# Expert weight loads of a mixture-of-experts encoder step: one transfer per matrix in place of two halves

### Which function is being tuned?

```python
def expert_block(args):
    xe, e = args
    gt = jnp.minimum(xe @ w_gate[e] + b_gate[e], SWIGLU_LIMIT)
    up = jnp.clip(xe @ w_up[e] + b_up[e], -SWIGLU_LIMIT, SWIGLU_LIMIT)
    h = gt * jax.nn.sigmoid(SWIGLU_ALPHA * gt) * (up + 1.0)
    return h @ w_down[e] + b_down[e]
...
# top-4 routing with softmax weights; the weighted expert outputs are added per token
xp = layer_norm(DN_ALPHA * xp + ff, ln2_g[l], ln2_b[l])
```

### Which lines change?

Each 4 MB matrix is loaded with one transfer. It has one semaphore for "landed", for which TensorE waits once, ahead of chunk 0, and one for "released", which TensorE raises after the last read of the whole matrix. The order of the loads, the buffers and the arithmetic are as before.

```diff
-        def load_halves(eng, buf, src, name, used=None, count=None):
-
-            step = src.shape[1] // 2
-            for h in range(2):
-                if used is not None:
-                    eng.wait_ge(sem(used[h]), count)
-                eng.dma_start(buf[:, 4 * h:4 * h + 4, :], src[:, step * h:step * h + step, :]).then_inc(sem(f"{name}_{h}"), 16)
+        def load_whole(eng, buf, src, name, used=None, count=None):
+
+            if used is not None:
+                eng.wait_ge(sem(used), count)
+            eng.dma_start(buf, src).then_inc(sem(name), 16)
...
-            load_halves(sp, WG[0], wg_v[0], "wg0")
+            load_whole(sp, WG[0], wg_v[0], "wg0")
...
-                    load_halves(sp, WG[par], weights(wg_v, e), f"wg{par}", ["gate_half", "gate_done"], used)
-                    load_halves(sp, WU[par], weights(wu_v, e), f"wu{par}", ["up_half", "up_done"], used)
-                    load_halves(sp, WD[par], weights(wd_v, e), f"wd{par}", ["down_half", "down_done"], used)
+                    load_whole(sp, WG[par], weights(wg_v, e), f"wg{par}", "gate_done", used)
+                    load_whole(sp, WU[par], weights(wu_v, e), f"wu{par}", "up_done", used)
+                    load_whole(sp, WD[par], weights(wd_v, e), f"wd{par}", "down_done", used)
...
-            def gate_or_up(bank, buf, loaded, count, which, half, done):
+            def gate_or_up(bank, buf, loaded, count, which, done):
 
                 for c in range(KC):
-                    if c % 4 == 0:
-                        pe.wait_ge(sem(f"{loaded}_{c // 4}"), count)
+                    if c == 0:
+                        pe.wait_ge(sem(loaded), count)
                     for q in range(Q):
                         ins = pe.matmul(PS[32 * q:32 * q + 32, bank, 0:256], xg[:, c % 2, c // 2, :],
                                         buf[:, c, 256 * q:256 * q + 256], start=(c == 0), stop=False)
-                    if c == KC // 2 - 1:
-                        ins.then_inc(sem(half), 1)
...
                         for ck in range(KC):
-                            if ck % 4 == 0:
-                                pe.wait_ge(sem(f"wd{par}_{ck // 4}"), q * 16 + 16)
+                            if ck == 0:
+                                pe.wait_ge(sem(f"wd{par}"), q * 16 + 16)
                             for n in range(Q):
                                 ins = pe.matmul(PS[32 * n:32 * n + 32, 2, 256:512], hT[:, ck % 2, ck // 2, :],
                                                 WD[par][:, ck, 256 * n:256 * n + 256], start=(ck == 0), stop=(ck == KC - 1))
-                            if ck == KC // 2 - 1:
-                                ins.then_inc(sem("down_half"), 1)
                         ins.then_inc(sem("down_done"), 1)
```

More of the change, by code:

```diff
@@ L321, in _ @@
             sp.wait_ge(sem("ktok_mm"), 6)
-            load_halves(sp, WU[0], wu_v[0], "wu0")
+            load_whole(sp, WU[0], wu_v[0], "wu0")
             sp.wait_ge(sem("mix_ready"), KC)
-            load_halves(sp, WD[0], wd_v[0], "wd0")
+            load_whole(sp, WD[0], wd_v[0], "wd0")
             sp.wait_ge(sem("out_mm"), 6)
-            load_halves(sp, WG[1], wg_v[1], "wg1")
+            load_whole(sp, WG[1], wg_v[1], "wg1")
             sp.wait_ge(sem("k_out"), 32)
-            load_halves(sp, WU[1], wu_v[1], "wu1")
+            load_whole(sp, WU[1], wu_v[1], "wu1")
             sp.wait_ge(sem("v_out"), 32)
             sp.wait_ge(sem("logit_mm"), 1)
-            load_halves(sp, WD[1], wd_v[1], "wd1")
+            load_whole(sp, WD[1], wd_v[1], "wd1")
             sp.wait_ge(sem("tables_done"), 1)
@@ L1274, in _ @@
                         pe.wait_ge(sem("scat_ready"), i + 1)
-                        gate_or_up(0, WG[par], f"wg{par}", q * 16 + 16, 0, "gate_half", "gate_done")
+                        gate_or_up(0, WG[par], f"wg{par}", q * 16 + 16, 0, "gate_done")
                         pe.wait_ge(sem("y_sb"), i + 1)
@@ L1278, in _ @@
                         pe.wait_ge(sem("h_ready"), i + 1)
-                        gate_or_up(1, WU[par], f"wu{par}", q * 16 + 16, 1, "up_half", "up_done")
+                        gate_or_up(1, WU[par], f"wu{par}", q * 16 + 16, 1, "up_done")
                         combine(i, 1)
```

### What did one profiled run look like?

How to read it: one execution, slowest core, us unless ns; L and a number is a source line. 1 busy time by engine, 2 the same in 40 slices (tenths; PEclk the granted TensorE clock), 3 DMA queues, 4 the chain that set the end, 5 groups by cost and what they waited for, 6 DMA issues and landing times.

```text
span 1498.6 us, 41568 instructions
## 1 busy us (share of the span) xinstructions
PE 1389.9 (93%) x17066; PEld 779.2 (52%) x17067; DVE 568.5 (38%) x1089; ACT 276.0 (18%) x576; POOL 112.0 (7%) x325
## 2 busy tenths in 40 slices
PE   7999999999996999999999999999998999779994
PEld 4777675476542555545545445454454544334542
DVE  1059971452253333333333333333333333223335
ACT  0111111342112111211112111211121211111112
POOL 1500000000000100100010001000010000000100
PEclk9999999999997999999999999999999999989997
DMA  7334332515667990399697997999999999999991
GB/s 236 113 135 144 104 122 105 175 57 200 245 252 331 428 422 41 155 427 425 272 428 316 427 427 292 426 425 429 427 424 427 427 427 424 427 427 427 424 387 35
DMA packets 62996, 458.63 MB, mean 306 GB/s; under 512 B 4340, under 2 KB 7012, under 8 KB 30173
## 3 DMA queue, kind: packets, MB, share of 16 engines
q1 hardware_dynamic: 62714, 457.98, 74.5%
q10 hardware_dynamic: 259, 0.33, 0.1%
HBM read 454.09 MB, written 4.73 MB: 306 GB/s over the span
## 4 chain that ended last, share of the span: by engine, by line
PE 80%; DMA 13%; issue 2%; DVE 2%; SPq 2%; ACT 1%; ACTq 0%; POOLq 0%; POOL 0%; DVEq 0%
PE PS L1235 23%; PE PS L975 14%; DMA SB<-in_w_down_dram 12%; PE PS L1300 12%; PE PS L1258 6%; PE PS L1218 5%; PE PS L948 3%; PE PS L1136 3%; PE PS L1017 3%; PE PS L1115 2%; PE PS L1056 2%; SPq L235 2%; PE PS L1241 1%; PE PS L1245 1%; DMA SB<-in_state_conv_dram 1%
## 5 line engine op out<-in xcount | busy, mean ns | idle before, releaser
L1235 PE MATMUL PS<-SB 128*32 128x256 f32 x7424 | 441.7, 391 | 49.9 <-issue 32.6
L1235 PEld LDWEIGHTS PS<-SB 128*32 128x32 f32 x7424 | 240.7, 113 | 234.5 <-issue 78.9
L864 DVE SCALAR_TENSOR_TENSOR SB<-PS,SB 128x1024 f32<-128x1024 f32 x177 | 194.9, 1101 | 75.6 <-PE PS L1258 75.6
L1300 PE MATMUL PS<-SB 128*32 128x256 f32 x3712 | 213.6, 381 | 6.4 <-DMA SB<-in_w_down_dram 6.4
L975 PE MATMUL PS<-SB 128*128 128x320 f32 x768 | 209.2, 436 | 0.0
L875 DVE TENSOR_SCALAR PS<-PS 128x256 f32<-128x256 f32 x58 | 25.1, 432 | 421.5 <-PE PS L1245 403.1
L975 PEld LDWEIGHTS PS<-SB 128*128 128x128 f32 x768 | 147.0, 192 | 61.4 <-issue 1.4
L1300 PEld LDWEIGHTS PS<-SB 128*32 128x32 f32 x3712 | 114.1, 110 | 87.8 <-issue 9.8
L1258 PE MATMUL PS<-SB 32*128 32x256 f32 (+1 forms) x1416 | 123.5, 418 | 4.0 <-DVE SB L864 3.4
L663 DVE SCALAR_TENSOR_TENSOR SB<-SB 128x350 f32<-128x350 f32 x240 | 118.6, 578 | 0.0
L1218 PE MATMUL PS<-SB 128*32 128x256 f32 (+1 forms) x1416 | 97.9, 390 | 7.3 <-POOL SB L436 7.3
(11 more groups left out here) (201 smaller groups left out, 918.4 us busy)
## 6 DMA issues: line engine op xcount, KB each, us to landing
SB<-in_w_gate_dram SPq DMA_DIRECT2D x64, 2048.0 KB, 24.3
SB<-in_w_up_dram SPq DMA_DIRECT2D x64, 2048.0 KB, 29.4
SB<-in_w_down_dram SPq DMA_DIRECT2D x64, 2048.0 KB, 31.4
SB<-in_w_in_dram SPq DMA_DIRECT2D x14, 2048.0 KB, 8.1
SB<-in_w_pw_dram SPq DMA_DIRECT2D x2, 2048.0 KB, 10.3
SB<-in_w_att_o_dram SPq DMA_DIRECT2D x2, 2048.0 KB, 7.7
SB<-in_w_out_dram SPq DMA_DIRECT2D x2, 2048.0 KB, 8.5
SB<-rev_bias SPq DMA_DIRECT2D x2, 1024.0 KB, 7.4
```

Of the source, the lines that this page charges most:

```text
L864: dve.scalar_tensor_tensor(y, ps, gcol[:, tt:tt + 1], y, ALU.mult, ALU.add).then_inc(sem("yadd"), 1)
L1235: ins = pe.matmul(PS[32 * q:32 * q + 32, bank, 0:256], xg[:, c % 2, c // 2, :], buf[:, c, 256 * q:256 * q + 256], start=(c == 0), stop=False)
L1300: ins = pe.matmul(PS[32 * n:32 * n + 32, 2, 256:512], hT[:, ck % 2, ck // 2, :], WD[par][:, ck, 256 * n:256 * n + 256], start=(ck == 0), s ...
```

### What were the times without the change?

| what | value |
|---|---|
| median of 3 runs (lowest to highest) | 1499.35 us (1498.79 to 1500.8) |
| the profiled execution's own time, and its span | 1500.32 us, 1498.6 us |
| TensorE matmuls busy | 1389.9 us, 93% of the span |
| gate and up matmuls (L1235) | 441.7 us in 7424 instructions |
| down matmuls (L1300) | 213.6 us in 3712 instructions |
| loads of w_gate, w_up, w_down | 64 each, 2048 KB each, median 24.3, 29.4 and 31.4 us from issue to landing |
| rate of the DMA in most of the 40 slices from slice 27 to slice 38 | 424 to 429 GB/s |

### What happened to the run time?

New time over old: 1.0062, so slower.

| | before | after |
|---|---|---|
| median of 4 runs (lowest to highest) | 1499.67 us (1498.79 to 1500.8) | 1509.1 us (1507.89 to 1509.97) |
| ratio, 95% interval | | 1.0062 [1.0044, 1.0079] |
| profiled execution's own time, and its span | 1500.32 us, 1498.6 us | 1508.8 us, 1507.1 us |

The change makes the kernel 9.4 us slower; in the two traces the difference is 8.5 us. Two groups of the page after hold most of it: line, engine, operation, count | busy us, mean ns of one | idle us of the engine just before them, and what ended most of it.

A forecast was written before the change was run, and what follows sets the result against it. The prediction took TensorE to bound the expert part at first and the weight stream later. Its terms, 2.1 + 1.7 + 5.3 + 3 = about 12 us of delay, gave 1511 us, range 1503 to 1519.

The forecast's parts named there:

- after about 922 us the weight stream, running without a pause, sets when TensorE ends: Expert part from the last restart at 922.45 us: 42 matrices back to back, landing at 1338.2 us; then TensorE never waits.
- 412 us for the bytes: Stream after the last restart: 42 matrices at 9.8 us each, leaving about 2 us of latency.
- this restart comes 2.1 us later: Last queue restart: it moves from the first half's issue to the second's, +2.1 us.
- new waits arise before it: Sixth matrix after the restarts before 922 us lands too late when whole: +2.5, +2.5 and about +0.3 us.
- the restart near 475 us: Earlier queue restart, said to have the same spacing as that at 723.88 us: +2.5 us.
- the last landing leaves 64 matmuls in place of 32: Down product at the last landing: 3.59 us of matmuls left in place of 1.93, +1.7 us.
- the stream keeps its rate: Weight stream: bytes stay, about 427 GB/s, 9.8 us per 4 MB matrix; no gain in the sum.
- the way to the other side: Larger transfers with less overhead: 2.5% on 42 matrices (10 us) plus fewer waits, ending at 1494 us; faster had chance 0.04.
- The term for the lower clock: TensorE after waits: half a matrix takes 3.53 instead of 1.93 us; two or three such stretches add about 3 us.
- the waits inside a matrix cost nothing: TensorE's matmuls: removing these waits saves nothing visible; 32 took 1.93 us and 64 took 3.59.

### Why was the prediction right, and which of its terms missed?

The prediction was 1511 us, range 1503 to 1519, slower with a chance of 0.90. Measured were 1509.1 us against 1499.67. The total was right and the main cause was the one forecast; of the terms some were too high and some too low, and that these largely made up for each other is luck. The main cause of the loss is the coarser handing over of each weight matrix in both directions. TensorE may start only when all 4 MB have landed, and a buffer is given back only when all of it has been read. Both delay TensorE and the loads where the queue of weight loads has run dry and starts again. With only the release made coarse the kernel took 1504.47 us against 1499.33, with only the landing made coarse 1505.8 us; with both, and the transfers still cut in two, 1515.16 us. The larger transfers themselves do not slow anything; with whole transfers the time is 1509.1 us.

All of it can be laid out at two cuts: the last time that the weight queue starts again after running dry, and the start of the matmuls behind the last wait for a down matrix, 42 matrices later.

| kernel, profiled execution | last restart, us | 42 matrices, us | from there to the end, us | span, us |
|---|---|---|---|---|
| before | 922.45 | 415.8 | 160.4 | 1498.6 |
| the change | 932.78 | 413.7 | 160.7 | 1507.1 |
| release coarse alone | 928.75 | 415.7 | 158.7 | 1503.2 |
| landing coarse alone | 926.27 | 415.8 | 159.1 | 1501.2 |
| both coarse, two transfers and two waits | 934.54 | 415.7 | 162.3 | 1512.6 |
| the change with two transfers, one wait | 933.92 | 415.8 | 158.9 | 1508.6 |

Point by point:

- That after about 922 us the weight stream, running without a pause, sets when TensorE ends held. In the kernels with two transfers per matrix, the time for the 42 matrices is the same within 0.1 us, whatever happened before. Its working had a slip that changes nothing in the sum: 415.8 us less 412 for the bytes leave nearly 4 us of latency, not 2.
- That this restart comes 2.1 us later because the first half of the gate matrix is no longer released early held: it moved by 10.3 us, and TensorE's lag accounts for 8.2 of them. The release matters at the gate, where the queue is dry: with only the up and down matrices released whole, the last restart stood at 923.02 us and the time at 1499.82 against 1499.33 us.
- That new waits arise before it, where the sixth matrix behind a restart, a down matrix, lands too late for TensorE, held in kind and was too low in size. The prediction put them at 2.5, 2.5 and 0.3 us, 5.3 in all. How much later TensorE ran than in the kernel before grew by 4.35, 3.15 and 0.68 us at these places, 8.2 in all. Of the first step, 0.8 us were there before any wait for weights and do not belong to the change: the first gate product took 6.28 us (mean granted clock 0.57) in place of 5.31 (0.68), and 5.34 in the run with both grains coarse and two transfers. So the waits cost 7.4 us. The place most in error is the restart near 475 us, which was taken to be like the one near 723 us: TensorE had already waited there for the second half (0.33 us), so that the later landing and the 64 matmuls behind it came on top in full, 3.6 us without the 0.8. In two places the up matrix, which lands fifth, made TensorE wait as well (1.99 and 0.94 us), which the prediction did not have; it adds nothing, as the down matrix behind it came later still.
- That the last landing leaves 64 matmuls in place of 32 held: 3.66 in place of 1.93 us, 1.7 us.
- The step that failed is that the stream keeps its rate. A matrix took 9.85 us in place of 9.90, 2.1 us over 42. Over 340 us inside the stretch (from 960 us before, from 970 us in the others) the DMA moved 426 GB/s before and in both runs with coarse grains and two transfers, and 428 GB/s in the change, so the gain is in the rate and not in the last landing. The profile's page counts 62996 DMA packets before and 53268 after; whether that makes the gain is not shown. The prediction had a faster stream only as the way to the other side, at 2.5%; it was 0.5%.
- The term for the lower clock, 3 us of cost, failed too: the traces have 0.8 us of cost ahead of the last restart and 1.7 us of gain behind the last wait. That the prediction's 5.3 and 3 us add up to 8.3, next to the 8.2 us measured, is therefore luck. Behind the last wait the change had one stretch at the lower clock less than the kernel before: a gate product took 3.66 us where it had taken 5.35. That took 1.7 us off the tail and hid the 1.7 us of the last 64 matmuls.
- That the waits inside a matrix cost nothing held: a block of 32 token slots (gate, up and down product) that waits for nothing takes 16.00 us with and without them.

The sum of the traces is 2.1 + 8.2 - 2.1 + 0.3 = 8.5 us, of which 2.1 are the later release, 8.2 TensorE's lag, -2.1 the faster stream and 0.3 the tail; the prediction's sum was 12.

The Trainium skill's page "DMA: Bandwidth & Descriptors", section "Bandwidth", measures transfers issued from GpSimd at 341 GB/s for 1 MB and 425 GB/s for 16 MB and advises large transfers. The sign agrees, and the size here is small: in a queue that always holds the next transfer, going from 2 to 4 MB brought 0.5%, as the 415.8 and 413.7 us show.

### What carries over to other kernels?

Before merging transfers, look for the moments at which the queue runs dry and starts again. In this kernel the first release set the start there, and the matrices behind it arrived only just in time, so that both the size of what is handed over and the size of what is given back were paid for. Where the queue held other loads, at the up and down matrices, a coarser release cost nothing that could be measured (1499.82 against 1499.33 us), and merging saved what the rate of the stream gained, here 0.5%. Delays of TensorE before the last such restart moved the whole stream behind it; delays after it were taken up by the wait for data (it ran 12.7 us late at 1011 us and 9.9 at the end of the stream). So the two have to be added up apart.

### What did the runs show of the hardware?

A product of 64 matmuls behind a pause of about 2 us took 3.66 us in some places and 5.35 in others. In the change, behind a wait of 4.91 us, one took 6.36 us; the granted clock (column PEclk) in the stretches of the change's trace shows both levels:

```profile
core 0: us, PE busy (x), PEclk, DMA share, GB/s
782.00:785.60 3.60, 3.56 (x64) 1.00 1.01 421
1307.00:1313.50 6.50, 6.36 (x68) 0.56 1.01 422
```

At 1.00 the clock is 2.4 GHz; a mean of 0.56 is a stretch spent mostly at 1.2 GHz. The Trainium skill, page "TensorE: Matmul & The Clock Gate", section "What's actually happening", names these two levels, idle and busy, and the trace agrees. Where the slower stretches fall differs between kernels even where neither waits for weights: behind the last wait the kernel before had two products of 5.35 us and the change one. This moves single executions by up to 1.7 us for each, where no wait for weights behind it takes that up.

Executions of one kernel also fell into two groups here: 1502.71 and 1502.94 us against 1505.8 to 1506.04 with the landing coarse alone, and 1510.35 against 1514.93 to 1515.4 us for the change with two transfers. Only one execution of each kernel was traced, so what parts the groups is not shown.
